# Moving the last width-31 convolutions and the moment products inside the issue order of TensorE

**Profile.** One profiled execution on the slowest core, in us unless ns is written; L12 is line 12 of the kernel. 1 busy time (PEld: TensorE's weight loads), 2 busy tenths in 40 slices (PEclk: granted clock), 3 DMA queues, 4 the chain that ended last, 5 costly groups with the idle time before them and its releaser, 6 DMA issues.

```text
span 687.9 us, 14478 instructions; the slowest of 8 cores (683.3 to 687.9 us)
## 1 busy us (share of the span) xinstructions
PE 649.0 (94%) x3987; PEld 318.7 (46%) x4062; DVE 466.3 (68%) x868; ACT 335.3 (49%) x588; POOL 49.9 (7%) x97
## 2 busy tenths in 40 slices
PE   1989999999999999999999999899999999999992
PEld 0434444444444444444455555446544555455440
DVE  4784557965578774587575548995568768745676
ACT  2723326564663334758623235565575432244673
POOL 0110010100000101101000011000001001000000
PEclk9999999999999999999999999999999999999997
DMA  8999999936282559956759689994507357371006
GB/s 190 201 200 209 221 166 218 161 62 91 36 118 33 75 79 192 157 143 96 236 135 252 138 124 179 262 102 82 94 15 113 73 107 128 65 124 32 1 32 248
DMA packets 45371, 89.25 MB, mean 130 GB/s; under 512 B 6240, under 2 KB 29280, under 8 KB 43872
## 3 DMA queue, kind: packets, MB, share of 16 engines
q0 software_dynamic: 13392, 45.85, 42.9%
q1 hardware_dynamic: 29312, 29.15, 17.1%
q10 hardware_dynamic: 2592, 13.33, 5.7%
HBM read 103.37 MB, written 16.06 MB: 174 GB/s over the span
## 4 chain that ended last, share of the span: by engine, by line
PE 79%; DMA 8%; DVE 6%; issue 4%; SPq 1%; ACT 1%; DVEq 1%; ACTq 0%
PE bank L599 26%; PE bank L721 17%; PE bank L730 16%; PE bank L746 6%; PE bank L736 4%; DMA h<-xp 3%; PE bank L607 3%; PE bank L663 2%; PE bank L709 2%; DMA Z<-glu 2%; DMA np_s<-wide_s 2%; PE bank L769 1%; PE bank L756 1%; DMA wide_s<-stp 1%; DVE dt L1168 1%
## 5 line engine op out<-in xcount | busy, mean ns | idle before, releaser
L599 PE MATMUL bank<-rows,wring 128*128 128x512 bf16 (+1 forms) x1191 | 233.7, 348 | 3.7 <-DVE glu L1016 1.3
L599 PEld LDWEIGHTS bank<-rows,wring 128*128 128x128 bf16 x1224 | 109.0, 98 | 118.1 <-issue 7.6
L730 PE MATMUL bank<-rows,wring 128*128 128x512 bf16 (+1 forms) x630 | 129.3, 346 | 0.6
L721 PE MATMUL bank<-rows,wring 128*128 128x512 bf16 (+1 forms) x626 | 120.0, 346 | 0.7
L730 PEld LDWEIGHTS bank<-rows,wring 128*128 128x128 bf16 x640 | 58.3, 98 | 62.8
L721 PEld LDWEIGHTS bank<-rows,wring 128*128 128x128 bf16 x640 | 56.6, 98 | 57.2 <-issue 0.9
L1120 DVE TENSOR_TENSOR h<-bank,h 128x512 f32<-128x512 f32 (+1 forms) x80 | 48.3, 610 | 47.0 <-PE bank L721 44.8
L800 ACT ACTIVATE stat<-h 128x512 bf16<-128x512 f32 (+1 forms) x104 | 56.1, 552 | 49.0 <-DVE h L1132 37.6
L1238 POOL DMA_DIRECT2D wring<-wts x74 | 39.6, 537 | 508.3 <-PE bank L599 188.2
L887 ACT ACTIVATE rows<-h 128x512 bf16<-128x512 f32 (+1 forms) x80 | 44.0, 563 | 48.4 <-DVE h L1120 46.5
L1126 DVE SCALAR_TENSOR_TENSOR at<-at,bank 128x512 f32<-128x512 f32 (+1 forms) x80 | 48.4, 605 | 27.8 <-ACT at L892 24.5
(11 more groups left out here) (110 smaller groups left out, 618.8 us busy)
## 6 DMA issues: line engine op xcount, KB each, us to landing
wring<-wts POOLq DMA_DIRECT2D x74, 512.0 KB, 8.3
Z<-glu SPq DMA_DIRECT2D x128, 67.0 KB, 5.7
h<-xp SPq DMA_DIRECT2D x8, 512.0 KB, 8.6
spared<-wring ACTq DMA_DIRECT2D x8, 512.0 KB, 8.5
wide<-xp ACTq DMA_DIRECT2D x2, 2048.0 KB, 11.6
wring<-spared POOLq DMA_DIRECT2D x8, 512.0 KB, 5.6
y_p<-h ACTq DMA_DIRECT2D x4, 1024.0 KB, 8.8
h<-xp SPq DMA_DIRECT2D x2, 2048.0 KB, 18.3
```

The costliest lines, as they stand in the source:

```text
L599: mm = pe.matmul(b[:, 0:T(t)], lhsT=wt(t, chunk, k), rhs=src[:, k, 0:T(t)], start=(k == 0), stop=(k == 7))
L721: mm = pe.matmul(b[:, 0:T(t)], lhsT=wt(t, chunk, k), rhs=yc(t)[:, k, 0:T(t)], start=(k == 0), stop=(k == 7))
L730: mm = pe.matmul(b[:, 0:T(t)], lhsT=wt(t, (f"gate{l}", oc), k), rhs=hb(t)[:, k, 0:T(t)], start=(k == 0), stop=(k == 7))
```

**Timings so far.**

| what | value |
|---|---|
| median of 3 runs | 693.01 us (692.03 to 814.1) |
| the profiled execution: time, and span of its slowest core | 689.43 us, 687.9 us |
| TensorE matmul busy | 649.0 us (94%) |
| VectorE busy | 466.3 us (68%) |
| ScalarE busy | 335.3 us (49%) |
| share of TensorE in the chain that ended last | 79% |
| mean granted TensorE clock, core 6 | 0.992 |

**Reference program.**

```python
proj = jnp.einsum('btd,de->bte', hn, w_in_even[j])
a_bg, a_cg, a_x, a_z, b_val, b_gate, b_z = _split(proj, EVEN_SPLITS)      # 7 x 512 columns
conv_a, nb_a = _causal_dwconv(buf_a[j], a_cg * a_x, conv_a_w[j])          # width 3
y_a = a_bg * conv_a * jax.nn.silu(a_z)
glu = b_val * jax.nn.sigmoid(b_gate)
conv_b, nb_b = _causal_dwconv(buf_b[j], glu, conv_b_w[j])                 # width 31
conv_b = conv_b + conv_b_bias[j]
y_b = jax.nn.silu(_layernorm(conv_b, ln_b_gamma[j], ln_b_beta[j])) * jax.nn.silu(b_z)
out = jnp.einsum('bte,ed->btd', jnp.concatenate([y_a, y_b], axis=-1), w_out_even[j])
h = h + out
```

**Patch.** In phase one (first line: units 0 and 1) `lnsum` stands behind the third `az` chunk instead of the fourth `cg` chunk, which in the list of chunks is one chunk earlier. In units 2 and 3 (second line) the last convolution stands behind the second `bg` chunk instead of the third `ax` chunk, three chunks earlier. In the samples (third line) the last convolution stands behind the third `ax` chunk instead of the third `bg` chunk, one chunk earlier. The operations and their number stay the same.

```diff
 PROJECTIONS = [("g", 0), ("v", 0), ("g", 1), ("v", 1), ("z", 0), ("z", 1), ("cg", 0), ("ax", 0), ("g", 2), ("v", 2), ("z", 2), ("bg", 0), ("az", 0), ("g", 3), ("v", 3), ("z", 3), ("cg", 1), ("ax", 1), ("bg", 1), ("az", 1), ("cg", 2), ("ax", 2), ("bg", 2), ("az", 2), ("cg", 3), ("ax", 3), ("az", 3), ("bg", 3)]
 FOLLOWERS = [collections.defaultdict(list, d) for d in (
-    {("v", 2): [("conv", 0)], ("az", 0): [("conv", 1)], ("ax", 1): [("conv", 2)], ("ax", 2): [("conv", 3)], ("cg", 3): [("lnsum",)]},
-    {("ax", 0): [("conv", 0)], ("v", 2): [("conv", 1)], ("ax", 1): [("conv", 2)], ("ax", 2): [("conv", 3)], ("az", 2): [("lnsum",)]},
-    {("z", 2): [("conv", 0)], ("g", 3): [("conv", 1)], ("bg", 1): [("conv", 2)], ("bg", 2): [("conv", 3)], ("az", 2): [("lnsum",)]})]
+    {("v", 2): [("conv", 0)], ("az", 0): [("conv", 1)], ("ax", 1): [("conv", 2)], ("ax", 2): [("conv", 3)], ("az", 2): [("lnsum",)]},
+    {("ax", 0): [("conv", 0)], ("v", 2): [("conv", 1)], ("ax", 1): [("conv", 2)], ("bg", 1): [("conv", 3)], ("az", 2): [("lnsum",)]},
+    {("z", 2): [("conv", 0)], ("g", 3): [("conv", 1)], ("bg", 1): [("conv", 2)], ("ax", 2): [("conv", 3)], ("az", 2): [("lnsum",)]})]
```

**After the run.** About level: a run takes 0.32% more time than it did.

The changed kernel takes 692.77 us (median of 20 runs), the kernel before takes 690.20 us (median of 20 runs; the 693.01 us above is the median of the first three of them). The ratio is 1.0032, with a 95% interval of 1.0018 to 1.0047: the change costs about 2.2 us. (The ratios are formed from the single executions and are not quotients of the medians.) The profiled execution took 691.91 us, its slowest core spans 690.4 us.

The account below looks back on a forecast made before the run. TensorE was taken to bound the kernel where the change acts. 693.0 us less 3.8 us in phase two plus 0.9 us in phase one gave 690.1 us, stated as 690.3 us; range 687.2 to 693.6 us.

Parts of the forecast that it names:

- I take half, 0.9 us more: Phase one, unit 1's moment products: one chunk earlier adds 0.9 us of about 1.7, as unit 0's norm clears VectorE sooner.
- the strongest way to slower: Phase one's wait grows 1.7 us, lowered clock costs another 1.7, phase two's wait only moves: 696.4 us; no own chance.
- their transposes and sums leave this crowded stretch: Phase two, before the samples' moment products near 442 us: earlier last convolutions relieve VectorE, busy 3.65 of 4.00 us.
- the 3.8 us: Phase two gain: the 1.9 us wait, 0.2 us of the other wait and the 1.7 us clock loss go.
- The clock term in phase two: Lower granted clock after the idle stretch near 442 us, 0.68 over 4 us and 0.86 over 3: 1.7 us regained.
- 0.2 us for a wait that reappears: Forecast raised from 690.1 to 690.3 us, as part of the wait may reappear behind the layer norm.

**Why the prediction was wrong.**

- **The outcome.** The forecast was 690.3 us from 693.0 us, 2.7 us faster. Measured was 692.77 us, which lies inside the range of 687.2 to 693.6 us, but against 690.20 us for the kernel before: 0.32% slower (interval 0.18 to 0.47%). The starting value of 693.0 us, the median of three runs, was 2.8 us too high, so the range held the time by luck, while the direction was missed.
- **The main cause.** Moving the moment products of units 0 and 1 one chunk forward is the whole loss. With that move alone the kernel took 1.0039 of the time before (1.0025 to 1.0054); with the convolutions of phase two alone it took 0.9997 (0.998 to 1.0014). The mean span over all cores rose by 2.3 us with the first move alone, by 0.2 us with the second and by 2.5 us with both. Unit 1's moment products reach TensorE before VectorE has made their operands: TensorE waits 2.37 + 0.59 us there, where it waited 0.59 us. From unit 1's last convolution to the first out matmul the way grew from 15.1 to at least 17.3 us on every core by this waiting. On most cores the granted clock then falls and takes up to 1.7 us more (18.95 us on a core where it fell, 17.27 us on one where it stayed, with the same waits). This second part is not all added to the time, since in the profiled execution the fall of the clock that stood in phase two on six cores before was gone. One core kept the full clock both before and after from unit 1's last convolution to phase two's first out matmul, and took 336.5 us for it before and 338.8 us after.
- **The step that failed in phase one: "I take half, 0.9 us more".** The argument was that unit 0's layer norm, moved ahead as well, would clear VectorE for unit 1's sums. It did the opposite. With unit 0's products alone moved, unit 1's products waited 0.65 us longer. In the changed kernel the pair sum starts 8.03 us after the convolution's start instead of 7.49 us, and a product of unit 0's norm holds VectorE's queue for 0.54 us, waiting for ScalarE. The sum that the trace after gives is: one chunk earlier, 1.73 us (24 matmuls take 5.19 us from start to start there, a chunk is eight), and the later pair sum, 0.54 us, together 2.3 us of wait (the waits grew by 2.37 us, the way by 2.2 us). The first of the two could be read before the change. The reading that one chunk earlier means one chunk more of waiting (1.7 us), with another 1.7 us for the clock and phase two's wait only moved, was given as the strongest way to slower, and it is what happened nearly term by term; counted from the 690.2 us that the kernel before really takes, it gives 693.6 us, against 692.77 us measured. The sum of the forecast had no term at all for the clock in phase one, where 0.9 to 1.8 us were lost on seven of eight cores.
- **What the wait is.** At unit 1's moment products it is VectorE's queue order, not the length of the sums. The convolution ends 4.9 us before its first transpose starts. With the transposes, squares and sums put ahead in their queues, and TensorE's order left as changed, both waits were gone and the way was 14.0 us on every core. The Trainium skill, "TensorE: Matmul & The Clock Gate", section "Architectural detail: the array is 16× 32×32, not 1× 128×128", calls the queues of ScalarE and VectorE strict FIFO; the trace agrees, with an operation whose input was ready at 117.0 us starting at 121.91 us. Only half of it was a gain: 12 us further on a new wait of 1.1 to 1.2 us for ScalarE's squares appeared on all eight cores, and 1.7 us of the 3.2 us won came back there. The mean span fell by 1.5 us; the median did not improve (693.67 us), and in the profiled execution the slowest core waited 4.7 us for the shifted copies of the first convolution.
- **The step that failed in phase two: "their transposes and sums leave this crowded stretch", and the 3.8 us.** They did leave, and the wait at the samples' moment products went, as forecast. But 2.5 us of waiting appeared directly behind those products, for VectorE's line 1075, the product that frees an accumulation bank. Two more runs postponed part of unit 2's layer norm on VectorE, with and without the moved convolutions: 2.5 and 2.3 us then stood at yet another place, and the shortest way from phase one's first out matmul to phase two's stayed at 321.4 to 322.0 us in all four kernels. In the kernel before, VectorE was busy 3.65 of 4.00 us in the window that the prediction quoted, and on core 1 it is busy 19.3 of the last 20.0 us before unit 2's out matmuls; that pointed at work rather than order. The prediction booked 0.2 us for a wait that reappears; it reappeared whole.
- **The clock term in phase two.** The 1.7 us were booked as certain to come back with the wait. A wait of about the same size remained, and with the convolutions of phase two alone the clock still fell behind it on four of eight cores (six before), for about 1.5 us each. In the changed kernel it fell behind it on none in the profiled execution. What decides on which core and in which execution the clock falls was not settled.
- **A cost that was not seen.** Three chunks earlier, unit 3's last convolution can find its shifted copies not yet there: with phase two alone it waited 1.3, 2.9 and 3.1 us for DMA on three cores. The later wait for VectorE was then shorter (1.3, 1.3 and 0.8 us instead of 2.5 us), which hid the first of these waits, but not the others: the core with 2.9 us kept the full clock and still needed 1.5 us more than the first. No core waits there in the profiled executions of the kernels that leave these convolutions in place.

**What to carry to other kernels.**

Before an operation that joins two engines is moved forward, measure when its operand is ready against when it will be asked for: if it waits already, every step forward is added to the wait. A short wait at a join says little by itself; read how busy the engine waited for is up to the next join, since when it is full the wait only moves on. And a time taken as the slowest of eight cores from three runs can be off by as much as the effect; stretches between two fixed operations, read on every core, told 0.5 us apart where the times could not.

**What the runs showed of the hardware.**

The granted clock of TensorE fell behind waits of 2.4 + 0.6 us in phase one and of 0.2 + 1.85 us in phase two, and not on every core with the same waits: with phase one's move alone the way from unit 1's last convolution to the first out matmul was 17.3 to 17.4 us on two cores and 18.3 to 19.0 us on six, in one execution. Stretches of 2 us behind such a wait read 0.57 and 0.58 and single microseconds within them 0.50, so they mix two levels, half (1.2 GHz) and full (2.4 GHz). The Trainium skill, "TensorE: Matmul & The Clock Gate", section "Part 1: The HAM clock gate (the "warmup" mystery)", names these two states, and says that the point of switching varies from run to run of one kernel. The rows agree with the levels, and show a like spread between the cores of one execution.

The shifted copies of the early convolutions (46 to 70 us from the start) land up to 6.2 us late on single cores, in a stretch that no kernel here changed. TensorE waited 2.2, 3.3, 4.7, 4.4 and 6.2 us for them on the slowest core of five kernels' profiled executions, and 0 to 1.3 us over all cores of those before and after. What delays them was not looked into.
